# Gathers of the last 32 tokens start beside the queries, and the wide tensor's rows change at up chunk 36

## The chip, the cores and the metric

The kernel runs on one core of a Trainium2 chip. The metric is the device time of one execution in microseconds; the figure of the kernel before is the median of 3 runs.

## What is computed

One residual block on 512 tokens of width 1024, in float32. Its first half (pooling mixer and attention) is untouched here. The second half, in which the change lies, looks up experts:

```python
q = (ht @ w_query).reshape(T, PEER_HEADS, 2, PEER_QUERY // 2)
s1 = einsum('thc,kc->thk', q[:, :, 0], sub_keys[0]);  s2 = einsum('thc,kc->thk', q[:, :, 1], sub_keys[1])
v1, i1 = lax.top_k(s1, 16);  v2, i2 = lax.top_k(s2, 16)
cand_s = v1[..., :, None] + v2[..., None, :]          # 256 candidates per token and head
top_s, top_pos = lax.top_k(cand_s, 16);  expert_idx = i1 * 128 + i2 at top_pos
gates = softmax(top_s)
a = gelu(einsum('thkd,td->thk', expert_u[expert_idx], x))
y = einsum('thk,thkd->td', gates * a, expert_v[expert_idx])
```

There are 8 heads, 128 keys per side and 16384 experts; each token uses 8 x 16 = 128 of them. The order of the 128 does not matter to the sum.

## The kernel before

Products of full precision are made of three products of split operands: a weight chunk (128 x 1024) is loaded to `raw` by SyncE, its high part `wh` is written by ScalarE (L541), its low part `wl = raw - wh` by GpSimd (L508) or, for some chunks, by VectorE (`split_lo`, L1521), and TensorE multiplies (L797 to L799). Chunks are numbered by `n`; `wh` and `wl` have four slots each, `raw` has three.

**The up stage.** After the mixers come 4 early up chunks, 16 query chunks (`QUERY_W`), 124 more up chunks (from `UP_W` on; `c = n - UP_W` counts them here, chunk 0 to 123) and 128 value chunks (from `V_W`). An up chunk computes 128 experts' activations for 352 of the 512 tokens, 24 products of 352 columns each. The other tokens are treated sparsely: the first 128 tokens and the last 32 (`FEW`) have the rows of their chosen experts gathered from memory.

**Gathers and dots.** GpSimd issues each gather as an indirect DMA (L521) of 128 rows into one of eight buffers `picked` (`ROWS`). VectorE's `dot` (L1364) multiplies a gathered buffer with the tensor `wide` in two PSUM banks and sums. There are 160 dots (`DOTS`): 32 for the last 32 tokens, with their rows four times over in `wide`, then 128 for the first 128 tokens. TensorE writes `wide` twice (`rows_to_wide`, L982 and L983): first in the query stage, then, after `UPS_FEW` up chunks and once 32 dots are done. Gather `j` waits for dot `j - 8` to be done, as it takes that dot's buffer; dot `j` waits for its gather and its turn. For the last 32 tokens ScalarE first moves the list of indices, `listed` to `moved` (L725), by four DMAs, so that partition `32 q + t` holds 32 of token `t`'s 128 experts.

**The order.** The place of each gather in GpSimd's queue is written by hand: `rows_after(n)` says which gathers follow the split of chunk `n`, and a gather that waits holds up the split of chunk `n + 1`. The place of each dot in VectorE's queue is written by hand too. VectorE picks the best experts in eight units (`UNITS`: token block, half of the heads), each by `retrieve` with four points at which dots can stand, after the first and second group of scores, after the candidates' top 16, and at the end; `DOTS_OF` says how many at each. Then come 5 and 6 dots around the softmax, `GATE_DOTS` in the gate stage (48 chunks, with one-hot products that make the dense gates), and the remaining ones between VectorE's late splits. The stages have `UPS_RETR`, `UPS_SOFT` and `UPS_GATE` chunks; the rest of the 124 is a tail. ScalarE takes the Exp of the softmax after the chunks of the first.

**The end of the up stage.** The value stage starts when TensorE has added the residual (`residual`, L1080: its first block waits for all 160 dots, its last for the Gelu of the last up chunk) and the first quad's weights are split. These are products of dense gates and activations, loaded back from memory four chunks at a time (`load_quad`, L423 and L427), multiplied by VectorE (`sent_product`, `kept_product`), high part by ScalarE (`weights_hi`, before the last Gelu), low part by VectorE (`weights_lo`, L1545 and L1548).

Of the kernel before, what the change touches and what calls it, by code (L numbers as in the profile page):

```python
# [8 lines left out]
ALU = mybir.AluOpType  # L9
# [3 lines left out]
P = 128  # L13
# [50 lines left out]
UNITS = ((3, 0), (0, 0), (3, 1), (0, 1), (1, 0), (1, 1), (2, 0), (2, 1))  # L64
DOTS_OF = {(0, 1): (0, 0, 1, 1), (1, 0): (3, 2, 3, 2), (1, 1): (3, 2, 3, 2), (2, 0): (3, 2, 3, 2),
           (2, 1): (0, 0, 3, 3)}
UPS_RETR, UPS_SOFT, UPS_GATE = 58, 6, 48
UP_SOFT = UP_EARLY + UPS_RETR
# [3 lines left out]
TAIL_W = UP_W + UP_REST - UP_EARLY  # L72
UPS_FEW = 49
MOVE_UP, FEW_GELU = 8, 52
ROWS_W = 11
DOTS_RETR = FEW + 6
DOTS_WAIT, DOTS_SOFT = 5, 11
DOTS_GATE = DOTS_RETR + DOTS_SOFT
GATE_DOTS = 84
SPLITS_ON_POOL = True  # L80
# [12 lines left out]
def program(nc, xvT, wst, consts, w_pool, keysT, uT, u, v, out):  # L93
# [6 lines left out]
    with ctx:  # L100
# [278 lines left out]
        def rows_after(n):  # L379

            c, gate, rest = n - UP_W, UP_GATE - UP_EARLY, UP_REST - UP_EARLY
            first = gate - ROWS_W
            tail = DOTS - first - GATE_DOTS
            retr = [j for j in range(first) if c == ROWS_W + j]
            gates = [first + i for i in range(GATE_DOTS) if c == gate + i * UPS_GATE // GATE_DOTS]
            last = [first + GATE_DOTS + i for i in range(tail) if c == rest + i * (NCH - UP_REST - 1) // tail]
            downs = [DOTS + i for i in range(PICKS) if n == (V_W + i - 2 if i >= ROWS else V_W - 2 + i // 2)]
            return retr + gates + last + downs
# [13 lines left out]
        def _(sp):  # L402
# [37 lines left out]
            for n in range(1, END_W):  # L440
                if n == 4:
                    sp.dma_start(wp[:, :, :], w_pool).then_inc(in_pool, 16)
                    sp.dma_start(keys[:, :, :], keysT).then_inc(in_keys, 16)
                c = n - V_W
                for q in range(QUADS):
                    if c == (1, 3, 5)[q] if q < LOADS else c == QUAD * q - 6:
                        load_quad(q)
                if RAW <= c < VRAW:
                    sp.wait_ge(x_free, 1)
                elif c >= VRAW:  # L450
                    sp.wait_ge(*low_done(n - VRAW))
                elif n >= RAW:
                    sp.wait_ge(*low_done(n - RAW))
                sp.dma_start(raw_of(n), weights(n)).then_inc(landed(n)[0], 16)
                if n in (1, 2):
                    load_x(n + 1)
                if n == 2:
                    sp.dma_start(cst[:, :], consts).then_inc(in_consts, 16)
# [15 lines left out]
        def _(pool):  # L474
            for n in range(END_W):
# [34 lines left out]
                for j in rows_after(n):  # L510
                    if j == 0:
                        pool.wait_ge(moved_in, 16 * (P // FEW))
                        pool.wait_ge(rows_t_ready, 1)
                    elif j == FEW:
                        pool.wait_ge(picks_ready, 1)
# [11 lines left out]
        def _(act):  # L527
# [164 lines left out]
            def save_scores(k):  # L692
# [3 lines left out]
                   .then_inc(sc_saved, 1)  # L696

            for k in range(NQ):
                n = QUERY_W + k
                act.wait_ge(w_used, n + 1)  # L700
                if k >= 2:
# [19 lines left out]
            for j in range(UP_EARLY, UP_SOFT):  # L721
                if j == UP_EARLY + MOVE_UP:
                    act.wait_ge(listed_ready, 1)
                    for q in range(P // FEW):
                        act.dma_start(moved[FEW * q:FEW * (q + 1), :], listed[P - FEW:P, FEW * q:FEW * (q + 1)])\  # L725
                           .then_inc(moved_in, 16)
                if j == UP_EARLY + FEW_GELU:
# [394 lines left out]
        def _(dve):  # L1122
# [254 lines left out]
            def retrieve(b, hg, dots):  # L1377

                point = iter(dots)

                heads = slice(4 * hg, 4 * hg + 4)
                square_ = [P, 4, TOPK, TOPK]
# [59 lines left out]

            def list_picks(b, of):

                fence()
                return dve.scalar_tensor_tensor(of, sel[:, 0, b, :, :].rearrange("p h k -> p (h k)"), float(NKEY),
                                                sel[:, 1, b, :, :].rearrange("p h k -> p (h k)"), ALU.mult, ALU.add)

            for unit in UNITS:
                retrieve(*unit, DOTS_OF.get(unit, (0, 0, 0, 0)))  # L1450
                if unit == (TB - 1, 1):
                    list_picks(TB - 1, listed[:, :]).then_inc(listed_ready, 1)
                elif unit == (0, 1):
                    list_picks(0, picks[:, :]).then_inc(picks_ready, 1)
            assert taken_dots == DOTS_RETR
# [95 lines left out]
            late_splits = [n for n in range(TAIL_W, V_W) if by_dve(n)]  # L1551
            left = DOTS - taken_dots
            for i, n in enumerate(late_splits):
                split_lo(n)
                dots_to(DOTS - left + (i + 1) * left // len(late_splits))
            dve.wait_ge(gp_used, FREE_BANKS + GROUPS)
            sent_product(0)
            kept_product(0)
            weights_lo(0)
            sent_product(1)  # L1560
# [82 lines left out]
```

## Time and profile before

| | us |
|---|---|
| median of 3 runs (1436.23 to 1438.94) | 1438.64 |
| profiled execution, whole | 1434.09 |
| its span | 1431.9 |
| TensorE busy (98% of the span) | 1402.8 |
| VectorE busy (78%) | 1113.4 |
| GpSimd busy (68%) | 973.5 |
| ScalarE busy (44%) | 630.7 |
| mean granted TensorE clock | 0.992 |

Names in the profile: PE is TensorE, DVE VectorE, ACT ScalarE, POOL GpSimd, SP SyncE; ACTq and the like are the issue of a DMA from that engine's queue. L508 is line 508 of the kernel. Times are counted from the start of the span. A granted clock of 1.00 is 2.4 GHz, 0.50 is 1.2 GHz. Idle time stands in brackets with what ended it.

### The profile page before, as it was taken

The page shows a single profiled execution, that of the slowest core. Times are in us where ns is not written, and L with a number is a line of the kernel's source. Part 1 is how long each engine was busy: PE and PEld are TensorE (multiplying, and loading weights), DVE is VectorE, ACT ScalarE, POOL GpSimd, SP SyncE. Part 2 cuts the span into 40 slices and gives each one's busy share as a digit, 9 for nine tenths or more (in the row PEclk, how much of TensorE's full clock was granted, in tenths as well). Part 3 has the DMA queues.
Part 4 walks back from the last instruction along what each step waited for, and adds up shares of the span by engine and source line. Part 5 has one row for each costly group of instructions (what it writes and reads, how often), then busy time and mean ns, then how long its engine had stood idle before and what let it go on. Part 6 is the DMA issues. An engine that isn't in the chain of part 4 may idle for free.

```text
span 1431.9 us, 20825 instructions
## 1 busy us (share of the span) xinstructions
PE 1402.8 (98%) x7567; PEld 1246.0 (87%) x7567; DVE 1113.4 (78%) x1974; ACT 630.7 (44%) x1027; POOL 973.5 (68%) x559
## 2 busy tenths in 40 slices
PE   9999999999999979999999999799999999999998
PEld 7766788899999979999999999688888888888887
DVE  6688551699999994989888896777777776777775
ACT  6775453333433324666666652333333333333332
POOL 3421544346988859777677777588878888888883
PEclk9999999999999989999999999899999999999999
DMA  6321333236988959899999999988888888888883
GB/s 229 104 88 46 103 109 103 89 99 216 336 305 295 304 183 331 312 340 378 390 374 387 339 315 417 397 336 339 340 341 340 309 335 341 341 339 314 332 299 118
DMA packets 127098, 394.23 MB, mean 275 GB/s; under 512 B 12472, under 2 KB 28984, under 8 KB 127040
## 3 DMA queue, kind: packets, MB, share of 16 engines
q1 hardware_dynamic: 70384, 200.60, 39.2%
q0 software_dynamic: 41472, 151.01, 28.0%
q10 hardware_dynamic: 15184, 41.98, 7.5%
q8 instruction: 20, 0.33, 0.1%
q14 instruction: 38, 0.31, 0.1%
HBM read 351.57 MB, written 41.96 MB: 275 GB/s over the span
## 4 chain that ended last, share of the span: by engine, by line
PE 69%; DVE 22%; POOL 2%; DMA 2%; ACT 2%; issue 2%; DVEq 0%; ACTq 0%
PE bank L797 20%; PE bank L798 19%; PE bank L799 19%; PE bank L1066 6%; DVE picked L1364 4%; DVE hit L1431 1%; DVE hit L1436 1%; DVE ku L1391 1%; DVE ku L1398 1%; POOL wl L508 1%; DVE sc L1392 1%; POOL picked L521 1%; DMA raw<-v_dram 1%; DVE pos L1415 1%; DVE pos L1422 1%
## 5 line engine op out<-in xcount | busy, mean ns | idle before, releaser
L508 POOL TENSOR_TENSOR wl<-raw,wh 128x1024 fp32r<-128x1024 f32 x202 | 485.9, 2406 | 174.0 <-ACT wh L541 171.0
L797 PE MATMUL bank<-hh,wh 128*128 128x352 f32 (+1 forms) x1184 | 407.5, 344 | 9.6 <-POOL wl L508 7.8
L799 PE MATMUL bank<-hh,wl 128*128 128x352 f32 (+1 forms) x1184 | 396.4, 335 | 0.0
L798 PE MATMUL bank<-hl,wh 128*128 128x352 f32 (+1 forms) x1184 | 396.2, 335 | 0.0
L541 ACT ACTIVATE wh<-raw 128x1024 fp32r<-128x1024 f32 (+1 forms) x217 | 228.1, 1051 | 233.6 <-PE bank L799 139.7
L797 PE MATMUL bank<-wh,Wh 128*128 128x512 f32 x768 | 299.5, 390 | 2.4 <-DVE Wl L1548 2.4
L799 PE MATMUL bank<-wh,Wl 128*128 128x512 f32 x768 | 299.3, 390 | 0.0
L798 PE MATMUL bank<-wl,Wh 128*128 128x512 f32 x768 | 299.3, 390 | 0.0
L797 PEld LDWEIGHTS bank<-hh,wh 128*128 128x128 f32 x1184 | 224.5, 190 | 18.1 <-issue 8.9
L798 PEld LDWEIGHTS bank<-hl,wh 128*128 128x128 f32 x1184 | 225.0, 190 | 7.1 <-issue 0.2
L799 PEld LDWEIGHTS bank<-hh,wl 128*128 128x128 f32 x1184 | 223.6, 189 | 7.6
L521 POOL DMA_INDIRECT picked<-v_dram,picks x128 | 192.8, 1506 | 25.5 <-issue 20.2
L1364 DVE SCALAR_TENSOR_TENSOR picked<-picked,wide 128x1024 f32<-128x1024 f32 x160 | 194.0, 1213 | 13.1 <-DMA picked<-u_dram,picks 8.6
L521 POOL DMA_INDIRECT picked<-u_dram,picks x128 | 124.0, 969 | 106.6 <-DVE picked L1364 92.8
L797 PEld LDWEIGHTS bank<-wh,Wh 128*128 128x128 f32 x768 | 144.5, 188 | 33.0 <-issue 2.8
L798 PEld LDWEIGHTS bank<-wl,Wh 128*128 128x128 f32 x768 | 144.5, 188 | 30.0
L799 PEld LDWEIGHTS bank<-wh,Wl 128*128 128x128 f32 x768 | 144.4, 188 | 30.0
L1515 DVE SCALAR_TENSOR_TENSOR wide<-picked,pick_a,wide 128x1024 f32<-128x1024 f32 x128 | 163.7, 1279 | 0.6
L508 POOL TENSOR_TENSOR wl<-xraw,wh 128x1024 fp32r<-128x1024 f32 x54 | 129.8, 2403 | 49.3 <-ACT wh L541 48.6
L541 ACT ACTIVATE wh<-xraw 128x1024 fp32r<-128x1024 f32 x72 | 76.4, 1061 | 195.0 <-PE bank L799 180.7
L1485 DVE TENSOR_TENSOR oh<-bank,slotT 128x1024 f32<-128x1024 f32 x96 | 117.3, 1221 | 32.9 <-PE bank L1066 27.6
L715 ACT ACTIVATE act_a<-bank 128x352 f32<-128x352 f32 x124 | 57.3, 462 | 135.3 <-PE bank L799 129.8
(217 smaller groups left out, 1683.4 us busy)
## 6 DMA issues: line engine op xcount, KB each, us to landing
raw<-uT_dram SPq DMA_DIRECT2D x128, 512.0 KB, 5.9
xraw<-v_dram SPq DMA_DIRECT2D x72, 512.0 KB, 8.8
raw<-v_dram SPq DMA_DIRECT2D x56, 512.0 KB, 8.8
a_dram<-act_a ACTq DMA_DIRECT2D x64, 352.0 KB, 5.7
wf<-a_dram SPq DMA_DIRECT2D x32, 704.0 KB, 6.6
raw<-wst_dram SPq DMA_DIRECT2D x40, 512.0 KB, 3.3
gates_dram<-gbuf ACTq DMA_DIRECT2D x32, 512.0 KB, 7.7
gt<-gates_dram SPq DMA_DIRECT2D x32, 512.0 KB, 3.9
```

The source lines that it names most:

```text
L508: pool.tensor_tensor(wl[:, n % SPLIT, :], raw_of(n), wh[:, n % SPLIT, :].bitcast(F32), ALU.subtract).then_inc(w_lo, 1)
L521: pool.indirect_dma_start(out=picked[:, j % ROWS, :], out_offset=None, in_=u if j < DOTS else v_rows, in_offset=bass.IndirectOffsetOnAxis( ...
L541: act.activation(wh[:, n % SPLIT, part], raw_of(n)[:, part], ACT.Copy).then_inc(w_hi, 1)
L715: act.activation(a_of(j), bank[n % 2][:, 0:AT], ACT.Gelu).then_inc(out_done, 1)
L797: pe.matmul(dst, ah, bh, start=start, stop=False)
L798: pe.matmul(dst, ah, bl, start=False, stop=False)
L799: return pe.matmul(dst, al, bh, start=False, stop=stop)
L1066: last = pe.matmul(bank[GP + of % 2][:, t * P:(t + 1) * P], oh[:, of % 2, 1, t, :], oh[:, of % 2, 0, t, :], start=True, stop=True)
L1364: dve.scalar_tensor_tensor(picked[:, j % ROWS, :], picked[:, j % ROWS, :], 1.0, wide[:, :], ALU.mult, ALU.mult, accum_out=few_a[:, 0, j:j ...
L1391: step(dve.max_index(ku[:, n, 0:8], kv[:, n, 0:8], sc[:, 8 * hg + n, b, :]))
L1485: equal = dve.tensor_tensor(oh[:, s], bank[IOTA_BANK][:, 0:P].unsqueeze(1).unsqueeze(1).broadcast_to(both), slotT[:, 0:2, at].unsqueeze(3) ...
L1515: dve.scalar_tensor_tensor(wide[:, :], picked[:, j % ROWS, :], pick_a[:, i:i + 1], wide[:, :], ALU.mult, ALU.add).then_inc(first_added, 1)
```

## The change

Six edits that belong together. The 8 heads of a unit's halves lie in turn in `best` and `sel` (heads 0, 2, 4, 6 and 1, 3, 5, 7 in place of 0 to 3 and 4 to 7), and the list of the last block is made in two halves, one after each of its units; ScalarE moves each half by four DMAs, the first before query 11 (`MOVE_QUERY`), the second where the whole list was moved. Gathers 0 to 7 follow the last query chunk and up chunks 0 to 2, two per chunk, gathers 8 to 39 follow chunks 4 to 35, one per chunk, and gather 40 on follow from chunk 41; before, gather `j` followed chunk `11 + j`. Dots are spread differently: 52 instead of 38 stand in the retrieval (from unit (3, 1) on), 86 instead of 84 in the gate stage, 11 instead of 27 behind it, the last 6 of them after the products of quad 0. The wide tensor changes after 36 chunks. The retrieval stage has 60 chunks instead of 58, so the tail has 10 instead of 12. Quad 0 is loaded before value chunk -4 instead of 1 on SyncE's queue.

```diff
 UNITS = ((3, 0), (0, 0), (3, 1), (0, 1), (1, 0), (1, 1), (2, 0), (2, 1))
-DOTS_OF = {(0, 1): (0, 0, 1, 1), (1, 0): (3, 2, 3, 2), (1, 1): (3, 2, 3, 2), (2, 0): (3, 2, 3, 2),
-           (2, 1): (0, 0, 3, 3)}
-UPS_RETR, UPS_SOFT, UPS_GATE = 58, 6, 48
+DOTS_OF = {(3, 1): (2, 1, 2, 1), (0, 1): (2, 3, 2, 3), (1, 0): (2, 2, 2, 2), (1, 1): (2, 2, 2, 2),
+           (2, 0): (2, 2, 3, 3), (2, 1): (3, 2, 3, 2)}
+UPS_RETR, UPS_SOFT, UPS_GATE = 60, 6, 48
...
-UPS_FEW = 49
-MOVE_UP, FEW_GELU = 8, 52
-ROWS_W = 11
-DOTS_RETR = FEW + 6
+UPS_FEW = 36
+MOVE_QUERY, MOVE_UP, FEW_GELU = 11, 8, 40
+ROWS_AT, ROWS_AGAIN = (-1, 4, 12), 41
+DOTS_RETR = FEW + 20
...
-GATE_DOTS = 84
+GATE_DOTS, GATE_ROWS = 86, 86
+DOTS_LATE = 6
...
         def rows_after(n):
...
-            first = gate - ROWS_W
-            tail = DOTS - first - GATE_DOTS
-            retr = [j for j in range(first) if c == ROWS_W + j]
+            first = FEW + ROWS + gate - ROWS_AGAIN
+            tail = DOTS - first - GATE_ROWS
+
+            def beside(j):
+
+                if j < ROWS:
+                    return ROWS_AT[0] + j // 2
+                if j < FEW // 2:
+                    return ROWS_AT[1] + j - ROWS
+                if j < FEW + ROWS:
+                    return ROWS_AT[2] + j - FEW // 2
+                return ROWS_AGAIN + j - FEW - ROWS
+
+            retr = [j for j in range(first) if c == beside(j)]
...
-                    if c == (1, 3, 5)[q] if q < LOADS else c == QUAD * q - 6:
+                    if c == (-4, 3, 5)[q] if q < LOADS else c == QUAD * q - 6:
                         load_quad(q)
...
-                    if j == 0:
-                        pool.wait_ge(moved_in, 16 * (P // FEW))
+                    if j in (0, FEW // 2):
+                        pool.wait_ge(moved_in, 16 * (P // FEW) * (1 if j == 0 else 2))
...
+            def move_list(half):
+
+                act.wait_ge(listed_ready, half + 1)
+                size = FEW // 2
+                for q in range(P // FEW):
+                    first = PICKS // 2 * half + size * q
+                    act.dma_start(moved[FEW * q:FEW * (q + 1), size * half:size * (half + 1)],
+                                  listed[P - FEW:P, first:first + size]).then_inc(moved_in, 16)
+
             for k in range(NQ):
                 n = QUERY_W + k
+                if k == MOVE_QUERY:
+                    move_list(0)
...
                 if j == UP_EARLY + MOVE_UP:
-                    act.wait_ge(listed_ready, 1)
-                    for q in range(P // FEW):
-                        act.dma_start(moved[FEW * q:FEW * (q + 1), :], listed[P - FEW:P, FEW * q:FEW * (q + 1)])\
-                           .then_inc(moved_in, 16)
+                    move_list(1)
...
-                heads = slice(4 * hg, 4 * hg + 4)
+                heads = slice(hg, PH, 2)
...
-                if unit == (TB - 1, 1):
-                    list_picks(TB - 1, listed[:, :]).then_inc(listed_ready, 1)
+                b, hg = unit
+                if b == TB - 1:
+                    list_picks(b, slice(hg, PH, 2), listed[:, 4 * TOPK * hg:4 * TOPK * (hg + 1)])\
+                        .then_inc(listed_ready, 1)
...
-            left = DOTS - taken_dots
+            left = DOTS - DOTS_LATE - taken_dots
             for i, n in enumerate(late_splits):
                 split_lo(n)
-                dots_to(DOTS - left + (i + 1) * left // len(late_splits))
+                dots_to(DOTS - DOTS_LATE - left + (i + 1) * left // len(late_splits))
             dve.wait_ge(gp_used, FREE_BANKS + GROUPS)
             sent_product(0)
             kept_product(0)
+            dots_to(DOTS)
             weights_lo(0)
```

## Rows read from the trace of the kernel before

**Rows 1.** TensorE's waits: line, releaser: us in total, times, longest.
```profile
PE bank L797 <- POOL wl L508: 7.8, 1, 7.8
PE bank L1080 <- ACT act_a L715: 7.0, 1, 7.0
```
**Rows 2.** Windows: us; busy PE, PEld, DVE, ACT, POOL; granted clock, DMA share, GB/s.
```profile
498.00:504.00 6.00, 6.00 (x24) 6.00 (x24) 5.90 (x41) 0.49 (x1) 4.38 (x3) 0.50 0.80 257
...
897.00:907.00 10.00, 4.68 (x14) 3.72 (x15) 4.64 (x2) 2.84 (x4) 5.21 (x4) 0.50 1.04 416
```
**Rows 3.** Timeline (start us, us, what) of GpSimd, 517 to 522 us.
```profile
517.88 0.96 POOL L521 DMA_INDIRECT picked<-u_dram,picks  x1 [15.33 <-DVE picked L1364]
518.86 2.35 POOL L508 TENSOR_TENSOR wl<-raw,wh 128x1024 fp32r<-128x1024 f32 x1
```
**Rows 4.** Timeline of VectorE, dots 32 and 33.
```profile
495.50 1.22 DVE L1364 SCALAR_TENSOR_TENSOR picked<-picked,wide 128x1024 f32<-128x1024 f32 x1
...
516.40 1.20 DVE L1364 SCALAR_TENSOR_TENSOR picked<-picked,wide 128x1024 f32<-128x1024 f32 x1
```
**Rows 5.** Timeline of VectorE, first instructions of units (0, 0) and (3, 1).
```profile
284.31 0.87 DVE L1388 MAX8 kv<-sc 128x8 f32<-128x128 f32 x4
...
311.88 0.86 DVE L1388 MAX8 kv<-sc 128x8 f32<-128x128 f32 x4
```
**Rows 6.** The same of units (1, 1) and (2, 0), ten dots between.
```profile
414.70 0.87 DVE L1388 MAX8 kv<-sc 128x8 f32<-128x128 f32 x4
...
455.52 0.87 DVE L1388 MAX8 kv<-sc 128x8 f32<-128x128 f32 x4
```
**Rows 7.** Timeline of ScalarE, copies of queries 11 and 12.
```profile
278.79 0.60 ACT L703 ACTIVATE qh<-bank 128x512 f32<-128x512 f32 x1 [4.31 <-PE bank L799]
...
285.14 0.60 ACT L703 ACTIVATE qh<-bank 128x512 f32<-128x512 f32 x1 [4.32 <-PE bank L799]
```
**Rows 8.** Timeline of ScalarE, Gelu of up chunk 0 and the list's move.
```profile
309.94 0.46 ACT L715 ACTIVATE act_a<-bank 128x352 f32<-128x352 f32 x1 [3.24 <-PE bank L799]
...
340.95 2.53 ACTq L725 DMA_DIRECT2D moved<-listed  x4
```
**Rows 9.** Timeline of TensorE around the wide tensor's change after chunk 48.
```profile
494.88 0.32 PE L799 MATMUL bank<-hh,wl 128*128 128x352 f32 x1
496.78 0.33 PE L982 MATMUL wide<-identr,hh 128*128 128x128 f32 x1 [1.58 <-DVE picked L1364]
...
499.56 0.60 PE L797 MATMUL bank<-hh,wh 128*128 128x352 f32 x1
```
**Rows 10.** Timeline of TensorE, first transposes of the picks.
```profile
567.15 0.60 PE L1032 MATMUL bank<-cst,sel 128*128 128x128 f32 x4
```
**Rows 11.** Timeline of ScalarE at the end of the up stage.
```profile
894.47 1.06 ACT L541 ACTIVATE wh<-raw 128x1024 fp32r<-128x1024 f32 x1 [11.33 <-DMA raw<-v_dram]
```
**Rows 12.** Timeline of VectorE there: products and low half of quad 0.
```profile
892.09 1.23 DVE L1530 TENSOR_TENSOR wf<-gt,wf 128x1024 f32<-128x1024 f32 x1 [0.68 <-DMA wf<-a_dram]
893.23 0.62 DVE L1540 TENSOR_TENSOR wf<-gbuf,wf 128x256 f32<-128x256 f32 x2
...
899.73 4.43 DVE L1548 TENSOR_TENSOR Wl<-wf,Wh 128x1408 fp32r<-128x1408 f32 x1
```
**Rows 13.** Timeline of TensorE there: residual and first value product.
```profile
890.16 1.91 PE L1080 MATMUL bank<-cst,xv 128*128 128x128 f32 x16
...
904.29 0.79 PE L797 MATMUL bank<-wh,Wh 128*128 128x512 f32 x1 [2.43 <-DVE Wl L1548]
```
**Rows 14.** Timeline of VectorE: small instructions beside an idle and a busy GpSimd, lists.
```profile
304.19 0.20 DVE L1425 TENSOR_SCALAR ab<-pos 128x64 uint32<-128x64 uint32 x1
...
331.75 1.26 DVE L1425 TENSOR_SCALAR ab<-pos 128x64 uint32<-128x64 uint32 x1
...
340.63 0.29 DVE L1446 SCALAR_TENSOR_TENSOR listed<-sel 128x128 uint32<-128x128 f32 x1
...
371.87 2.11 DVE L1446 SCALAR_TENSOR_TENSOR picks<-sel 128x128 uint32<-128x128 f32 x1
```

## What the change should do to the time

> **What bounds the kernel now.** I read the page's busy shares first: TensorE is busy 98% of the span, so the time is its work, which the change leaves alone, plus what it loses in waits and at the lower clock. So the next view is TensorE's waits [rows 1]: two of any size, 7.8 and 7.0 us, beside 1.6 at the wide tensor [rows 9] and 2.4 ahead of the value stage [rows 13]. The windows [rows 2] show a granted clock of half, 1.2 GHz, in stretches near those waits (there are three, two stand); 6 us of it do the work of about 3.
>
> The 7.8 us stand beside 15.33 us in which GpSimd waits for a dot [rows 3]. A gather into one of eight row buffers waits for the dot eight rows earlier, and the low half of the next weight chunk stands behind that gather on GpSimd. In VectorE's timeline [rows 4] dot 32 begins at 495.50 and dot 33 at 516.40: the first half of unit (2, 1) holds no dots. The 1.6 us are the change of the wide tensor after 49 up chunks, which waits for dot 32. The 7.0 us belong to the end of the up stage, below.
>
> **The rows of the last 32 tokens.** A unit without dots takes 311.88 - 284.31 = 27.57 us [rows 5]; unit (1, 1), with ten, takes 455.52 - 414.70 = 40.82 [rows 6]. So a dot costs 13.25 / 10 = 1.325 us. VectorE is full from the second score group of unit (3, 0) on, so its clock is a sum. Unit (3, 1) starts at 311.9 as before, plus 0.3 for the first half list (the whole list took 0.29, [rows 14]): 312.2. With 6 dots it ends at 347.7, and the second half list at 348.0. Unit (0, 1) with 10 dots ends at 388.8; its list of picks, bounded by the 0.29 and the 2.11 us of the two lists in the trace [rows 14], I take at 2.1, the same instruction in the same place: 390.9. Units (1, 0) and (1, 1) hold 8 dots each, 27.57 + 10.6 = 38.2 apiece: dot 32 ends at 467.3, dot 31 at 466.0. Before, dot 32 ended at 496.7; the change advances it by 29 us.
>
> But the change of the wide tensor moves from chunk 49 to chunk 36. A chunk of 24 products takes (495.20 - 309.9) / 48 = 3.86 us [rows 8, 9], so 13 chunks are 50 us. TensorE would stand there at 495.2 - 50.2 = 445.0, 22 us before dot 32. The wait is a little longer still, because row 38 is issued behind chunk 34's split and waits for dot 31, and chunk 35's split stands behind it. From the end of dot 33 at 517.6 to the first product of chunk 52 at 521.35 the trace has 3.75 us for just this chain [rows 1, 3, 4]. So chunk 35 starts at 466.0 + 3.75 = 469.75 and ends at 473.6. The 16 products of the wide tensor take about 1.8 us at full clock, of the 2.8 in which they run half at either level [rows 9]: chunk 36 starts at 475.4.
>
> Behind that I find no wait. Dots 33 to 52 end by about 552, the softmax's Exp comes after chunk 59 at 475.4 + 24 x 3.86 = 568, and gathers 40 onward need dots some 15 us older. The 29 chunks to the first transpose of the picks take 111.9 us: it falls at 587.3. Before it stood at 567.15 [rows 10], but after 63 chunks, not 65; with two more that is 574.9. **Loss in this stage: 587.3 - 574.9 = 12.4 us.** The 7.8 and the 1.6 us, the two low stretches beside them and smaller waits, 16 us in all, have gone; some 28.5 us (475.4 - 1.8 - 445.0) stand in their place, spread over chunks 10 to 35 wherever the next gather waits for a dot.
>
> A wait of this kind can bring the low clock; the last of them, before chunk 35, is about 3 us. If it does, one stretch like 498 to 504 costs 3 us [rows 2], otherwise nothing; no row decides, and I take the middle, 1.5. Earlier low stretches are swallowed by the next wait.
>
> **ScalarE's two moves of the list** issue four DMAs each, 2.53 us [rows 8]. The first stands before query 11's copy (278.79) and waits for unit (3, 0), whose successor starts at 284.31 [rows 5, 7]: with 0.3 for the list and 2.5 for the issues the copy comes at 287.2, and TensorE, which finished query 12 at 285.14, loses 2.6 us. Gathers 0 and 1, behind the last query's split on GpSimd, go out near 291, well before the first dot at 317. The second move waits for the half list of 348.0 and holds ScalarE until 350.5, so chunk 10, whose bank it empties, starts near 351, where the pitch gives 309.9 + 9 x 3.86 = 344.6. Both are priced at nothing, because the wait for dot 31 is later than either; if that cover were gone they would cost 2.6 and up to 6 us.
>
> **The end of the up stage.** Its last chunk ends at 890.16, the transposes of the residual need about 3.6 us of TensorE, and the value stage starts at 904.29, not 893.8 [rows 13]: 10.5 us lost, and 1.4 more at the low clock up to 907 [rows 2]. The chain in the trace: 27 dots with their gathers fill the DMA engines (share 1.04, 416 GB/s, [rows 2]); a value chunk lands late and holds ScalarE for 11.33 us [rows 11]; behind it stand the last Gelus and the first weights' high half; VectorE's first products wait for the 160th dot, until 892.09, and its low half takes 4.43 us more [rows 12].
>
> After the change 11 dots are left in this tail, 9 gathers instead of 23, and 10 chunks instead of 12. Gates and activations of the first quad are loaded five chunks earlier on SyncE's queue, ahead of the raw loads of chunks 120 on; the semaphores that they wait for are those of the gate stage, which is then at its end, so I price that at nothing (a raw load has three chunks of slack). VectorE multiplies them (1.23 + 0.62 us) before the last 6 dots (8 us). Counted from the tail's start: chunk 119 ends at 6 x 3.86 = 23.2; the high half of chunk 123, its split and a dot, 1.1 to 1.3 us each, bring 26.9, the products 28.8, six dots 36.7; ScalarE's first weights (0.3 and 1.4 us) come behind chunk 122's end at 34.7 and its splitting, near 37.4; the low half is done at 42.1. TensorE ends its chunks at 38.6 and its residual at 42.2. That would be no loss at all. I take 2 us, with 0 and 5 as bounds, since late value chunks may still hold ScalarE. **Gain: 11.9 - 2 = 9.9 us**, bounds 6.9 and 11.9.
>
> **The rest** has one answer. Two more dots in the gate stage are 2.7 us of VectorE over 48 chunks in which TensorE never waits for it; Gelu of the 32 dots at chunk 40 finds them done; heads in turn change strides in `best` and `sel`, not sizes.
>
> **The sum**: 12.4 + 1.5 - 9.9 = +4.0 us on the profiled execution (span 1431.9, 1434.09 with what lies around it): 1438.1. The median of the runs shown is 4.5 us above that execution, and I carry this over: 1442.7.
>
> **The port, weighed.** VectorE's small `ab` instruction took 0.20 us at 304.19, while GpSimd idled, and 1.26 at 331.75, beside its split [rows 14]. The Trainium skill, "SBUF — State Buffer", section "Who interferes with whom", says that VectorE and GpSimd share a port pair which one of them locks for a whole instruction; the pair of rows agrees. By that rule GpSimd's waits for dots shorten VectorE's units; that is the second rival, by which the sum is -2 instead of +4.0.
>
> **The rivals.**
> Tail as full as before: raw value chunks land late again, because quad 0, the gathers of the value rows and three raw loads still meet. Place: ScalarE's wait at the last chunks; point: ScalarE waiting over 5 us for such a chunk, where it waited 11.33 [rows 11]. For it: share 1.04 [rows 2]. Against it: 14 gathers of 0.5 MB fewer in the tail. Price: 8 of the 9.9 us, time 1438.64 + 12 = 1450.7.
>
> Not slower: the port. With GpSimd idle more, VectorE's four units up to dot 31 and its list of picks shorten. Ten dots of 1.22 us [rows 4] leave 40.82 - 27.57 - 12.2 = 1.05 us of a unit to everything else, four of them 4.2; the list could fall from 2.11 to 0.29 [rows 14]. That is 6 us at most, and dot 31 falls at 460. Net -2, and with the whole of the tail's 11.9 us and no low clock -5. Time 1436.6. It decides if dot 31 ends before 462. Against it: it takes the whole of both bounds, and GpSimd still has a split and a gather per chunk, whose durations do not change.
>
> The dots keep up, so that chunk 36 comes near 445 and the stage loses nothing: -26 us, 1413. It needs units of 22 us, and no row has one.
>
> **How the numbers follow.** Forecast 0.56 (+1 to +9), full tail 0.18, port 0.20, dots keep up 0.06. About 0.2%, 2.9 us, is what a measurement of this kernel can tell from no change. Of the forecast a quarter lies within it, 0.14, and 0.02 below; of the port case half, 0.10, lies within, 0.05 below and 0.05 above. Faster 0.06 + 0.05 + 0.02 = 0.13, within 0.24, slower 0.40 + 0.05 + 0.18 = 0.63. The range leaves out the last rival and the ends of the others: 1435.5 to 1452.5.
>
> **What would show it.** A wait of TensorE in the row of the wide tensor or at the split before it, with chunk 36 starting near 475; GpSimd's gathers waiting for dots at 340 to 467, none after 476; the transposes at 586 to 590; the value stage 4 to 6 us behind the last up chunk. It would be wrong if chunk 36 started before 462, if GpSimd's gathers waited after the wide tensor's change, or if ScalarE again waited over 5 us for a value chunk.

## The result and the profile after

The changed kernel takes 1447.52 us (median of 6 runs, 1444.85 to 1448.67), the kernel before 1437.18 (6 runs, 1435.93 to 1438.94): ratio 1.0069, 95% interval 1.0056 to 1.0082, or 10.3 us slower. The forecast was 1442.7 with a range of 1435.5 to 1452.5. The direction was right and the time lies in the range, but the forecast's loss was 4.0 us, and it is two and a half times that. On the profiled execution 1438.1 had been forecast and 1446.98 came, 8.9 us more.

The profiled execution took 1446.98 us with a span of 1445.2, 13.3 more than the span before. (Before's profiled execution lay 3.1 us under the 1437.18, this one 0.5 under its own median; that is why the spans differ by more than the medians.) The page's first part, and TensorE's waits (line, releaser: us in total, times, longest), of the kernel after:

```profile
PE 1407.3 (97%) x7567; PEld 1248.0 (86%) x7567; DVE 1111.8 (77%) x1974; ACT 629.4 (44%) x1027; POOL 977.0 (68%) x560
```

```profile
PE bank L817 <- POOL wl L520: 22.6, 9, 4.8
PE bank L817 <- DVE Wl L1570: 3.5, 1, 3.5
PE bank L1013 <- ACT qh L726: 3.1, 2, 2.9
```

One wait of 7.8 us for GpSimd's low half [rows 1] became nine with 22.6 together. The 7.0 us for a Gelu [rows 1] and the 1.6 at the wide tensor [rows 9] are gone. New are 2.9 at the queries, and 3.5 in the value stage, ahead of its second quad; the 2.4 ahead of the first [rows 13] are gone.

TensorE's timeline of the kernel after at the marks that the forecast named (start us, us, what, in brackets the wait before it):

```profile
475.87 0.42 PE L817 MATMUL bank<-hh,wh 128*128 128x352 f32 x1 [2.86 <-POOL wl L520]
...
479.81 0.22 PE L1002 MATMUL wide<-identr,hh 128*128 128x128 f32 x1
...
481.55 0.37 PE L817 MATMUL bank<-hh,wh 128*128 128x352 f32 x1
...
593.73 0.49 PE L1052 MATMUL bank<-cst,sel 128*128 128x128 f32 x3
...
909.03 1.91 PE L1100 MATMUL bank<-cst,xv 128*128 128x128 f32 x16
...
912.44 0.48 PE L817 MATMUL bank<-wh,Wh 128*128 128x512 f32 x1
...
932.52 0.79 PE L817 MATMUL bank<-wh,Wh 128*128 128x512 f32 x1 [3.48 <-DVE Wl L1570]
```

Three differences make up the 13.3 us:

| stretch | before | after | difference | forecast |
|---|---|---|---|---|
| first transposes of the picks, at equal work | 574.9 | 593.73 | +18.8 | +12.4, +1.5 for the clock |
| last up chunk's end to the value stage | 14.1 | 3.4 | -10.7 | -9.9, with 1.4 at the low clock |
| value stage to the end of the span | 527.6 | 532.8 | +5.2 | 0 |

(Between the transposes and the last up chunk nothing changed: that chunk ends at 909.03 for 890.16, 18.9 later.) Two marks were missed: the transposes come at 593.73 for 586 to 590, and the value stage 3.4 us behind the last chunk for 4 to 6.

### The profile page after: what moved, and what is told of

It reads as the page before. It is cut to its first block, busy times and chain, and to the rows that moved or that the text cites. A ratio compares the mean times of both kernels' runs of the same rounds, so it can differ in the third digit from the quotient of the medians.

```text
span 1445.2 us, 20837 instructions
## 1 busy us (share of the span) xinstructions
PE 1407.3 (97%) x7567; PEld 1248.0 (86%) x7567; DVE 1111.8 (77%) x1974; ACT 629.4 (44%) x1027; POOL 977.0 (68%) x560
## 4 chain that ended last, share of the span: by engine, by line
PE 77%; DVE 18%; ACT 2%; issue 1%; DMA 1%; POOL 0%; DVEq 0%; SPq 0%; ACTq 0%
PE bank L817 22%; PE bank L818 22%; PE bank L819 22%; PE bank L1086 6%; DVE picked L1384 3%; DVE hit L1451 1%; DVE hit L1456 1%; DVE ku L1411 1%; DVE ku L1418 1%; DVE sc L1412 1%; DVE ab L1445 1%; DVE pos L1435 1%; DVE pos L1442 1%; DVE kv L1415 1%; DVE sel L1460 1%
## 5 line engine op out<-in xcount | busy, mean ns | idle before, releaser
L817 PE MATMUL bank<-hh,wh 128*128 128x352 f32 (+1 forms) x1184 | 409.6, 346 | 23.1 <-POOL wl L520 22.6
L817 PEld LDWEIGHTS bank<-wh,Wh 128*128 128x128 f32 x768 | 144.8, 189 | 33.9 <-issue 3.9
```

Of the source, the lines that this page charges most:

```text
L817: pe.matmul(dst, ah, bh, start=start, stop=False)
```

## The experiments

Ratios are to the kernel before, measured beside each run; differences "to after" are between medians, against 1447.52. The kernel before lay at 1436.2 to 1436.6 beside these runs and at 1437.18 beside the kernel after, so some 1 us of such a difference says nothing.

**1. late_ab: are the late dots late because of the port?** In the forecast chunk 36 begins at 475.4; it began at 481.55, because dot 31 ended at 472.1 and dot 32 at 473.5, and not at 466.0 and 467.3. Both dots in VectorE's timeline of the kernel after:

```profile
470.92 1.21 DVE L1384 SCALAR_TENSOR_TENSOR picked<-picked,wide 128x1024 f32<-128x1024 f32 x1
...
472.25 1.22 DVE L1384 SCALAR_TENSOR_TENSOR picked<-picked,wide 128x1024 f32<-128x1024 f32 x1
```

VectorE's and GpSimd's timelines of the same kernel, in unit (1, 0), point at a small instruction:

```profile
420.05 1.22 DVE L1384 SCALAR_TENSOR_TENSOR picked<-picked,wide 128x1024 f32<-128x1024 f32 x1
420.54 0.96 POOL L533 DMA_INDIRECT picked<-u_dram,moved  x1 [5.17 <-DVE picked L1384]
...
421.20 2.80 DVE L1445 TENSOR_SCALAR ab<-pos 128x64 uint32<-128x64 uint32 x1
421.53 2.41 POOL L520 TENSOR_TENSOR wl<-raw,wh 128x1024 fp32r<-128x1024 f32 x1
423.92 0.18 DVE L1446 TENSOR_SCALAR ab<-pos 128x64 uint32<-128x64 uint32 x1
```

A dot at 418.74 frees the row that GpSimd's gather waits for; the gather is out at 421.50, and the split behind it runs until 423.94. VectorE, one more dot later, comes to its first `ab` instruction at 421.20 and finishes it at 424.00, with the split: 2.80 us for what takes 0.20 beside an idle GpSimd [rows 14]. The same end shows elsewhere: each of the twelve pairs that last over 1 us in the kernels before and after ends 0.15 to 0.17 us behind the end of a split. The edit moves the dots of a unit's third point behind the `ab` pair, so that the split that they release falls beside larger instructions.

```diff
-                dots_to(taken_dots + next(point))
                 fence()
...
                 step(dve.tensor_copy(abf[:, :, :, :], ab[:, :, :, :]))
+                dots_to(taken_dots + next(point))
                 fence()
```

> The kernel after, with the dots of a unit's third point moved behind the two small `ab` instructions and their copy, instead of ahead of them. Port theory: in the kernel after those two instructions take 2.6 to 2.9 us in units (3, 1) to (1, 1), 0.33 beside an idle GpSimd, because the dots just ahead of them release a gather and with it GpSimd's split. With the dots behind them GpSimd is still waiting: `ab` falls to about 0.5, dot 32 ends near 466 instead of 473.5, chunk 36 starts near 474 instead of 481.5, and the time falls by about 7 us (5 to 9). Rival, that units are longer because of dots and gathers themselves: `ab` may fall but dot 32 stays within 2 us of 473.5, time within 2 us of the kernel after.

Measured: 1438.34, ratio 1.0009 (0.9995 to 1.0023), 9.2 us under after. VectorE's timeline of late_ab in the same unit:

```profile
414.77 0.20 DVE L1444 TENSOR_SCALAR ab<-pos 128x64 uint32<-128x64 uint32 x1
...
414.88 0.19 DVE L1445 TENSOR_SCALAR ab<-pos 128x64 uint32<-128x64 uint32 x1
...
415.30 1.21 DVE L1384 SCALAR_TENSOR_TENSOR picked<-picked,wide 128x1024 f32<-128x1024 f32 x1
```

The split that those dots release runs from 418.11 to 420.47, beside the two `hit` products on 128x1024 elements; they take 2.35 us together, and a single one takes 1.21 to 1.23 in before, after and late_ab, with a split beside it and without, so nothing is lost there. The two instructions of the pair take, by unit, in us:

| | (3,0) | (0,0) | (3,1) | (0,1) | (1,0) | (1,1) | (2,0) | (2,1) |
|---|---|---|---|---|---|---|---|---|
| before | 0.38 | 0.38 | 1.44 | 1.69 | 1.32 | 1.32 | 1.65 | 1.26 |
| after | 0.39 | 1.63 | 2.61 | 2.63 | 2.98 | 2.60 | 0.38 | 1.55 |
| late_ab | 0.38 | 2.39 | 0.38 | 0.38 | 0.38 | 0.38 | 0.38 | 1.42 |

From unit (0, 0) to (1, 1) the pairs of after take 12.5 us, those of late_ab 3.9: 8.5 less, and dot 32 ends 8.9 earlier (464.5), chunk 36 begins 8.0 earlier (473.51). The theory holds.

**2. before_ab: the same move in the kernel before.** What does it give where fewer gathers wait?

```diff
-                dots_to(taken_dots + next(point))
...
                 step(dve.tensor_copy(abf[:, :, :, :], ab[:, :, :, :]))
+                dots_to(taken_dots + next(point))
```

> The kernel before with the third point's dots behind `ab`. Port theory: `ab` takes 1.3 to 1.7 us per unit there, and in units (1, 0) to (2, 1) it falls to 0.4 to 0.8; dots 32 and 33 come 3 to 5 us earlier, the 1.6 us at the wide tensor go with the low stretch behind them, the 7.8 us shrink: -5 us (-2 to -8). Rival, that the port costs only where a dot of the third point releases the gather that GpSimd waits for, as in the kernel after: within 1.5 us of the kernel before.

Measured: 1431.79, ratio 0.9968 (0.9956 to 0.998). That is 4.5 us less, near the 5 of the port theory: the pairs of the last four units take 0.38 or 0.39 us for 1.26 to 1.65 (that of unit (0, 1) grew from 1.69 to 2.38). Dot 32 ends at 493.8 for 496.7, the wait at the wide tensor is gone, and the picks' transposes begin at 562.94 for 567.15. The wait for a gather's dot grew from 7.8 us [rows 1] to this (TensorE's waits of before_ab):

```profile
PE bank L797 <- POOL wl L508: 9.9, 1, 9.9
```

The gather behind dot 33 goes out 2.3 us earlier, at 515.58 for 517.88 [rows 3], but TensorE comes to it 2.3 + 2.1 = 4.4 us earlier: half of what it gained goes into this wait.

**3. quad1_first: the new wait in the value stage.** The chain that ended last, in the kernel after, from the residual to the second quad (start us, us, what):

```profile
911.82 0.89 PE bank L1100 x8
912.70 0.02 issue
912.72 0.34 SPq L466
913.06 0.04 issue
913.11 8.97 DMA xraw<-v_dram
...
923.36 1.27 ACT Wh L794
...
924.93 0.88 DVE pick_a L1534
...
928.16 1.28 DVE wide L1537
...
930.78 1.62 DVE Wl L1570
932.40 0.12 issue
932.52 0.79 PE bank L817
```

SyncE may load more value chunks only when the residual's transposes have freed the memory; ScalarE splits them before it does quad 1's weights and the picks' Gelu; VectorE multiplies two rows of picks before it makes quad 1's low half. Before, the same chain ran from 901.86 to 920.28, and TensorE came to quad 1 at 922.09, a margin of 1.8 us; VectorE's low half and TensorE's first product of quad 1 in the kernel before:

```profile
918.66 1.61 DVE L1548 TENSOR_TENSOR Wl<-wf,Wh 128x1408 fp32r<-128x1408 f32 x1
...
922.09 0.39 PE L797 MATMUL bank<-wh,Wh 128*128 128x512 f32 x1
```

There TensorE had waited 2.43 us ahead of quad 0 [rows 13] and lost 1.4 at the low clock. After, it leaves the residual and starts at once, and the chain takes 19.7 us for 18.4: TensorE wants quad 1 at 929.0, and waits 3.48 us. Then it runs at the low level, 1.2 GHz, as the second of two windows of the kernel after shows; the first is for later (us; busy PE, PEld, DVE, ACT, POOL; granted clock, DMA share, GB/s):

```profile
468.00:482.00 14.00, 11.14 (x75) 10.86 (x74) 10.57 (x40) 3.75 (x6) 9.38 (x6) 1.00 0.62 202
...
932.00:938.00 6.00, 5.48 (x13) 4.33 (x14) 6.00 (x7) 1.67 (x2) 4.28 (x3) 0.50 0.96 339
```

The edit makes quad 1's low half before the rows of picks.

```diff
                 split_lo(V_W + first + QUAD - 1)
+                if q == 1:
+                    weights_lo(q)
                 add_row(first)
...
-                if q < QUADS:
+                if 1 < q < QUADS:
                     weights_lo(q)
```

> The kernel after, with the low half of quad 1's weights ahead of the first two added value rows on VectorE. Theory: the 3.48 us that TensorE waits at 929 and the low clock behind it come from VectorE, which adds two rows and multiplies quad 2 before that low half, the first row behind ScalarE's Gelu of the picks. The low half ends near 928 instead of 932.4, the wait is at most 1 us, no low stretch follows: -5 us (-3 to -7). Rival, that the landing of the value chunks after the residual sets it: the wait stays at 2 us or more, time within 1.5 us of the kernel after.

Measured: 1442.25, ratio 1.0042 (1.0028 to 1.0056), 5.3 under after. VectorE's low half of quad 1 in quad1_first, and the wait that is left in TensorE's view:

```profile
925.02 1.61 DVE L1570 TENSOR_TENSOR Wl<-wf,Wh 128x1408 fp32r<-128x1408 f32 x1
```

```profile
PE bank L817 <- DVE Wl L1570: 0.9, 1, 0.9
```

It is made 5.8 us sooner, and the wait before quad 1 has gone, with the low clock behind it; the 0.9 us stand before a later quad. From the first value product to the end of the span this profile takes 527.4 us, for 532.8 in after and 527.6 in before. So the 5.2 us in the table's last row are this chain.

**4. tail_undone: the change without its two edits of the tail.**

```diff
-DOTS_LATE = 6
+DOTS_LATE = 0
...
-                    if c == (-4, 3, 5)[q] if q < LOADS else c == QUAD * q - 6:
+                    if c == (1, 3, 5)[q] if q < LOADS else c == QUAD * q - 6:
```

> The kernel after, with quad 0 loaded before value chunk 1 again and all dots ahead of its products. Theory: the early load and the late dots are what lets the residual end 3.4 us behind the last up chunk instead of 11.7; without them quad 0 lands late, ScalarE and VectorE follow, and the residual ends 8 to 12 us behind the last chunk: +5 us (+3 to +9). Rival, that 14 fewer gathers in the tail are enough: the residual ends within 5 us of the last chunk, time within 2 us of the kernel after.

Measured: 1445.78, ratio 1.0058 (1.0036 to 1.0079), 1.7 under after. In the whole time the early load and the late dots save nothing. TensorE's timeline of tail_undone:

```profile
916.91 0.53 PE L817 MATMUL bank<-wh,Wh 128*128 128x512 f32 x1 [2.83 <-DVE Wl L1570]
```

The 2.8 us stand in front of quad 0 instead of in front of quad 1: with the later start the chain of experiment 3 is hidden again, and TensorE's part of the value stage takes 524.1 us for 529.1. So the two edits do bring the value stage forward: its first product comes 6.6 us behind the last up chunk here and 3.4 in after, and quad 1 takes these 3.2 us back. But the old 7.0 us [rows 1] do not return: 7.5 of the 10.7 us come without the two edits. Both kernels share 14 gathers and 16 dots fewer in the tail, and two chunks fewer; which of these freed it was not separated, nor were the two edits tried with quad 1's chain shortened.

**5. before_tail: these two edits alone, in the kernel before.**

```diff
+DOTS_LATE = 6
...
-                    if c == (1, 3, 5)[q] if q < LOADS else c == QUAD * q - 6:
+                    if c == (-4, 3, 5)[q] if q < LOADS else c == QUAD * q - 6:
...
-            left = DOTS - taken_dots
+            left = DOTS - DOTS_LATE - taken_dots
...
             kept_product(0)
+            dots_to(DOTS)
             weights_lo(0)
```

> The kernel before with the tail edits alone: quad 0 loaded before value chunk -4, the last 6 of 27 dots behind its products. Theory after tail_undone: the value stage is held by a chain that starts when the residual ends (value chunks 3 on, quad 1's weights), and these edits move the residual only where gathers leave room; with 23 gathers in the tail they do little: -1 us (-4 to +2). Rival, the working of the prediction, by which the order of load and dots is what frees the tail: -8 us.

Measured: 1439.24, ratio 1.0022 (1.0006 to 1.0037): slower by 2.9, which is beyond the +2 of the theory. TensorE's timeline of before_tail:

```profile
876.00 0.63 PE L798 MATMUL bank<-hh,wh 128*128 128x352 f32 x1 [4.96 <-ACT act_a L716]
...
902.57 1.97 PE L1081 MATMUL wide<-cst,xv 128*128 128x128 f32 x8 [3.01 <-DVE picked L1365]
```

The second row replaces the 7.0 us [rows 1], and the first row gives it back: ScalarE, whose Gelu TensorE waits for at 876, had itself waited 10.5 us, until 874.45, for a raw up chunk, one of those loaded behind quad 0's gates and activations on SyncE's queue.

**6. moves_late: the list's two moves, priced at nothing.** They are issued one query and three chunks later.

```diff
-MOVE_QUERY, MOVE_UP, FEW_GELU = 11, 8, 40
+MOVE_QUERY, MOVE_UP, FEW_GELU = 12, 11, 40
```

> The kernel after with ScalarE's moves of the list before query 12 and up chunk 11 instead of 11 and 8. Theory, as predicted: the 2.9 us at the queries and the wait at chunk 10 go, but dot 31 comes when it came, so chunk 36 starts at 481.5 within 1 us and the time stays within 1.5 us of the kernel after. Rival: they add to the path, -3 to -7 us.

Measured: 1444.93, ratio 1.0059 (1.0039 to 1.0079), 2.6 under after. By the medians that lies between the two theories, but by the ratios it is 1.4 us, and the intervals overlap: no gain is shown. The 2.9 us at the queries are gone, yet chunk 36 starts only 1.8 earlier, at 479.72. The pair of unit (0, 0) took 0.38 for 1.63 and that of (0, 1) 0.94 for 2.63, the other units changed little, and dots 31 and 32 and chunk 35 come 3.2 us earlier; then chunk 35 with the wide tensor takes 7.1 us for 5.7: the window from 472 to 479 has a granted clock of 0.76, that of after 1.00. So the cover held in the forecast's sense (the wait for dot 31 is later). By this one profile the moves shift TensorE and GpSimd against VectorE, and with them which `ab` pairs meet a split; that was not tested separately.

**7. few41: is the early change of the wide tensor the loss?** Only its place goes to the 41st chunk.

```diff
-UPS_FEW = 36
-MOVE_QUERY, MOVE_UP, FEW_GELU = 11, 8, 40
+UPS_FEW = 41
+MOVE_QUERY, MOVE_UP, FEW_GELU = 11, 8, 44
```

> The kernel after with the wide tensor changing after 41 chunks and nothing else moved (Gelu of the 32 dots at chunk 44). Theory: the place of the change costs nothing by itself; TensorE is held before it by the splits that stand behind gathers 8 to 39, each waiting for its dot, so chunk 35 starts near 476 as before. The 5 chunks moved ahead of the change delay dots 33 on by some 19 us, which have that much slack only in part: time within 3 us of the kernel after. Rival: the wait for dot 32 at the change is the loss, and five chunks (19 us) ahead of it fill it: -10 us or more.

Measured: 1458.78, ratio 1.015 (1.013 to 1.017): 11.3 slower than after, which neither theory had. TensorE's and VectorE's waits of few41, each a view of its own:

```profile
PE bank L817 <- POOL wl L520: 26.2, 10, 4.8
```

```profile
DVE picked L1384 <- PE wide L1003: 23.8, 1, 23.8
```

Chunk 35 begins at 476.45, 0.6 us from its place in after. So TensorE was not held by the change of the tensor but by the splits behind gathers whose dots are not done. And now VectorE, which has no dots left for the old rows, waits 23.8 us for the new ones: dot 33 ends at 504.1 for 483.0.

**8. gathers_late36: the gathers alone.** The wide tensor changes at chunk 36 as in the change; gathers 8 to 39 are issued at the first chunk at which the dot that frees their row is done, by the dot times of earlier runs.

```diff
-            retr = [j for j in range(first) if c == beside(j)]
+            places = [-1, -1, 0, 0, 1, 1, 2, 2, 4, 4, 6, 9, 9, 11, ..., 65]
+            first = len(places)
+            tail = DOTS - first - GATE_ROWS
+            retr = [j for j in range(first) if c == places[j]]
```

> The kernel after with the wide tensor still changing after 36 chunks, but gathers 8 to 39 placed at the chunks of wide41_all, so that GpSimd does not hold a split for them. Theory: TensorE then runs to the end of chunk 35 near 450 to 455 (the move of the list costs some 6 us at chunk 10) and waits there once for dot 32, which ends near 465 since GpSimd's splits no longer follow the third point's dots: chunk 36 near 467 instead of 481.5, time -14 us (-8 to -17). Rival, that the loss is that of the early change alone: TensorE still waits to about 475 there, -6 us or less.

Measured: 1434.33, ratio 0.998 (0.997 to 0.9991), 13.2 under after. None of the nine waits for splits is left; the largest wait is now, in TensorE's view of gathers_late36:

```profile
PE wide L1005 <- DVE picked L1387: 10.3, 1, 10.3
```

TensorE runs to 453.0 and waits for dot 32, which ends at 463.3; chunk 36 starts at 466.79 for 481.55. VectorE gains too, and that is the larger part. Of the 14.8 us by which chunk 36 comes earlier, 10.2 are dot 32: the pairs from unit (0, 0) to (1, 1) take 3.6 us for 12.5, and the list of picks 0.29 for 1.50. With the gathers placed later, fewer splits meet these small instructions. The other 4.5 us are the stalls behind the splits.

**9. wide44: gathers by dot times, and the change at chunk 44,** behind dot 32.

```diff
-UPS_RETR, UPS_SOFT, UPS_GATE = 60, 6, 48
+UPS_RETR, UPS_SOFT, UPS_GATE = 63, 6, 48
...
-UPS_FEW = 36
+UPS_FEW = 44
...
-            retr = [j for j in range(first) if c == beside(j)]
+            places = [-1, -1, 0, 0, 1, 1, 2, 2, 4, 4, 6, 9, 9, 12, ..., 68]
+            retr = [j for j in range(first) if c == places[j]]
```

> The kernel after, with the wide tensor changing after 44 chunks instead of 36, each gather placed at the first chunk at which its dot is done by the kernel after's trace, and 63 retrieval chunks instead of 60 so that ScalarE's Exp does not come early. Theory: TensorE's waits of chunks 10 to 35 come from gathers placed ahead of their dots; they go, all but the one behind ScalarE's second move of the list (some 6 us at chunk 10, no longer covered) and 2.9 at the queries. The first transposes, now after 68 chunks, come near 577 instead of 593.7 + 3 x 3.86 = 605: -28 us, time 1420 (1414 to 1428). Rival, that VectorE sets the stage whatever the place of the gathers (52 dots and eight units end near 555, the softmax behind it): the waits move to the softmax or to the gate stage, and less than 10 us are gained.

Measured: 1429.68, ratio 0.9943 (0.9925 to 0.9961), 17.8 under after where 28 had been expected, which neither theory had. No wait of TensorE's for a split is left, but chunk 44 is too late for VectorE, as its waits in wide44 show:

```profile
DVE picked L1387 <- PE wide L1006: 17.4, 1, 17.4
```

The retrieval ends later by this, and TensorE waits 2.5 and 3.0 us in the softmax for it.

**10. wide41_all: everything found together.** The change at chunk 41, 62 retrieval chunks, gathers by dot times, the list's moves later, the pair before the dots, quad 1 before the picks.

```diff
-UPS_RETR, UPS_SOFT, UPS_GATE = 60, 6, 48
+UPS_RETR, UPS_SOFT, UPS_GATE = 62, 6, 48
...
-UPS_FEW = 36
-MOVE_QUERY, MOVE_UP, FEW_GELU = 11, 8, 40
+UPS_FEW = 41
+MOVE_QUERY, MOVE_UP, FEW_GELU = 12, 11, 44
...
+            retr = [j for j in range(first) if c == places[j]]
...
                 step(dve.tensor_copy(abf[:, :, :, :], ab[:, :, :, :]))
+                dots_to(taken_dots + next(point))
...
+                if q == 1:
+                    weights_lo(q)
...
-                if q < QUADS:
+                if 1 < q < QUADS:
                     weights_lo(q)
```

> The kernel after with what the first four runs point to: the wide tensor changes after 41 chunks, the gathers are placed by the dots' times in the trace of wide44, 62 retrieval chunks, ScalarE's two moves of the list before query 12 and chunk 11, the third point's dots behind `ab`, quad 1's low half first. Theory: dot 32 ends near 464 and TensorE arrives at 306 + 41 x 3.86 = 464, so neither waits; the first transposes, after 67 chunks, come near 567 where the kernel after would have 593.7 + 2 x 3.86 = 601; with 5 us from the value stage and some 5 us lost again at the softmax and the gate stage's start, 1413 (1406 to 1421). Rival, that VectorE or the gathers' transfers set this stage anyway: 1425 or more, as wide44.

Measured: 1413.59 (1410.4 to 1415.43), ratio 0.9838 (0.9817 to 0.9858): 1.6% less than before, and 33.9 us under after. The page's first part and TensorE's largest waits of wide41_all:

```profile
PE 1398.9 (99%) x7567; PEld 1243.7 (88%) x7567; DVE 1108.5 (79%) x1973; ACT 632.7 (45%) x1027; POOL 982.3 (70%) x561
```

```profile
PE bank L1089 <- DVE oh L1525: 3.1, 1, 3.1
PE bank L820 <- DVE Wl L1573: 2.5, 1, 2.5
```

All eight pairs take 0.38 us. Dot 32 ends at 463.3 and TensorE comes to the wide tensor at 464.97 without a wait; the picks' transposes begin at 567.28, at the time of before's [rows 10], with four up chunks more behind them (67 for 63).

## Why the prediction was right, and where it was wrong

**Right: what holds TensorE.** The chain was named: a gather waits for the dot eight rows earlier, the next low half stands behind it, and TensorE behind that. GpSimd's waits of the kernel after, from 320 to 476 us:

```profile
POOL picked L533 <- DVE picked L1384: 50.9, 13, 7.2
```

From 476 to 560 there is none, as forecast. From the end of dot 31 (472.13) to chunk 35 (475.87) the trace has 3.74 us, for 3.75 taken from [rows 1, 3, 4]; the 16 products of the wide tensor take 1.74 us for 1.8. few41 and gathers_late36 show that the gathers' places cost the time: with the wide tensor changed at the same chunk, placing them later gives 13.2 us. Only 4.5 us of what chunk 36 gains there is this chain of TensorE's; 10.2 are the earlier dot 32, of which the next step is the reason.

**Luck in the number.** The forecast carries 4.5 us that the median of the kernel before lay over its profiled execution; with six runs that was 3.1, and in the kernel after it is 0.5. So the median came 4.8 us over the forecast, where the execution came 8.9 over. And the range reached to 1452.5 for the rival of the full tail, not for what the time was lost to.

**Wrong in size: "dot 32 ends at 467.3".** This failed in the units' lengths. 27.57 us and 1.325 per dot come from units with a pair of 0.38 and 1.32 us [rows 5, 6]; from (0, 0) to (1, 1) they hold 5 x 0.38 + 32 x 0.094 = 4.9 us for `ab`, and the trace has 12.5. Of these 7.6 us 6.2 arrived at dot 32; the list of picks gave back 0.6 (1.50 for 2.1), and other parts of the units the rest. The rival of the port had the mechanism and the wrong sign: it took GpSimd's waits as time in which VectorE runs free. But each wait ends with a dot, and the split then starts a gather later, just where the unit's `ab` stands. The pair's rows were in the trace, 0.20 and 1.26 [rows 14], and so was the order of the code; what was missing was the question at which instruction of VectorE the released split would fall. The Trainium skill, "SBUF — State Buffer", section "Who interferes with whom", has a lock of the shared port for whole instructions; late_ab agrees, 0.20 us for 2.80.

**Missed: the 1.5 us for the clock.** Low stretches came behind earlier waits and were swallowed, as forecast, but none followed the last, 2.86 us. The window from 468 to 482 us in experiment 3, with this wait, chunk 35 and the wide tensor, has the full level, 2.4 GHz, throughout. That was one of two outcomes: in tail_undone the wait before chunk 35 is 4.4 us, the granted clock from 476 to 480 is 0.61 where after has 1.00, and the chunk with the wide tensor takes 7.2 us for 5.7.

**Right in sum, not in all its parts: the tail's 9.9 us.** TensorE lost nothing between residual and value stage (3.4 us), within the bounds. The forecast built this on the early load and the late dots too. They bring the start of the value stage forward by 3.2 us, which quad 1 takes back: tail_undone is no slower without them, and before_tail is slower with them alone. And quad 0's load, "priced at nothing" on SyncE's queue with three chunks of slack, is followed by a wait of 5.0 us at 876 in before_tail, where 23 gathers are left in the tail; in the kernel after, with 9, no such wait stands. The forecast's own sign of error did come: ScalarE waited again for a value chunk, in its timeline of the kernel after

```profile
920.25 1.06 ACT L553 ACTIVATE wh<-xraw 128x1024 fp32r<-128x1024 f32 x1 [10.55 <-DMA xraw<-v_dram]
```

but behind the high half of quad 0, so that it hurt quad 1 and not the start of the stage. The rival of the full tail had 8 us for this; the part that came back is 5.2.

**Missed: what is late next.** "Gain: 11.9 - 2" ended the reckoning at the first value product. The chain from the residual to quad 1 had 1.8 us to spare in the trace of before. Taking away the 2.43 us of waiting and the 1.4 of low clock that TensorE had beside that chain uses up 2.0 us more than this, and the chain came 1.3 longer: nearly the 3.48 us that stand 16 us later. quad1_first took 5.3 us back with three lines.

**Nearly right: the list's moves.** The wait at the queries is 2.9 us (2.6 forecast). Chunk 10 waits 4.4 us and starts at 354.30 (near 351 forecast), but not for the move alone: ScalarE has emptied its bank at 353.74, and GpSimd's split ends at 354.17, behind a gather that waited 5.52 us for a dot, in GpSimd's timeline of the kernel after:

```profile
350.85 0.95 POOL L533 DMA_INDIRECT picked<-u_dram,moved  x1 [5.52 <-DVE picked L1384]
351.81 2.36 POOL L520 TENSOR_TENSOR wl<-raw,wh 128x1024 fp32r<-128x1024 f32 x1
```

In moves_late 1.9 us of this wait are left. Both moves are hidden by dot 31, as said; what moves_late may have gained goes with the pairs' phase.

Put together, +18.8 - 10.7 + 5.2 stand in place of +13.9 - 9.9 + 0. The port adds 6.2 and quad 1 5.2; the clock and the tail give back 2.3.

## What to carry to other kernels

A gather into a ring of buffers belongs at the first place where the reader that frees its buffer is done; an earlier issue only stalls what stands behind it on its queue. Here that was the bounding engine's next operand, and small instructions of VectorE met the released splits besides (13 us together). When work on one engine releases work on another, look which instruction of the first is running when the second starts: a tiny one can be stretched to the length of a large one, and changing places with a neighbour undoes that. When a wait is taken away, follow the chains that start at the same event and note the margin of each; here one with 1.8 us to spare was the next wait.

## What was not expected of the hardware

An instruction on 128x64 elements took between 0.19 and 2.80 us, by whether GpSimd's split of 128x1024 ran beside it; two of them a unit, over five units, were worth 8.5 us. The same shows in the value weights: the subtraction on 128x128 elements at 908.36 in the kernel after took 2.03 us, with a split until 910.22, and 0.29 at 899.52 in the kernel before, with none. Size does not protect: the low half of quad 0 on 128x1408 elements took 4.43 us in the kernel before [rows 12], with the split from 900.31 to 902.67 inside it, and 1.61 in the kernel after, where the split had just ended; in wide41_all it is 4.45 again, and the 2.5 us that TensorE still waits there are for it. The large `hit` products beside a split (late_ab, 2.35 us for two) were not stretched; they read one operand from a PSUM bank (`hit<-bank,cst`), the stretched ones read none from there. That this is the reason was not tested. Nor does starting first save an instruction: by the profile VectorE's was the earlier one in two of these cases (421.20 and 421.53, 899.73 and 900.31). And the effect is set by phase: shifting the start of the stage by 2.9 us (moves_late) changed two of the eight pairs by 1.3 and 1.7 us and left others as they were.
